# Every second expert weight piece loaded through GpSimd's DMA queue in place of SyncE's

### What does this kernel compute?

```
logits = xt @ router_w + router_b
top_logit, top_idx = lax.top_k(logits, 2)
top_w = softmax(top_logit)
# for each block of rows of one expert e:
h = silu(xb @ wg[e]) * (xb @ wu[e])     # wg, wu: 1024 x 2816
y = (h @ wd[e]) * w[:, None]            # wd: 2816 x 1024
out = zeros.at[row_tok].add(y)
```

### What does the change do?

From job 2 on, the pieces with odd i (16 of the 33 of a job) are issued by GpSimd, in its own program, on the same condition as before. They signal a semaphore of their own for each slot, `pool_in`, and `home` counts each slot's loads by queue. SyncE's loop skips them.

```diff
+def POOL_LOADS(J, i):
+    return J > 1 and i % 2 == 1
+
+
 def home(J, i):
 
     if isinstance(J, int):
-        r, s = divmod(J * FFP + i, SLOTS)
-        return s, 16 * (r + 1 + (STREAM // RING if s < RING else 0))
+        m = J * FFP + i
+        s = m % SLOTS
+        mine = POOL_LOADS(J, i)
+        r = sum(POOL_LOADS(*divmod(o, FFP)) == mine for o in range(s, m, SLOTS))
+        return s, 16 * (r + 1 + (STREAM // RING if s < RING and not mine else 0))
     s = i % RING
-    loads = len(range(s, NJ * FFP, SLOTS))
+    loads = sum(not POOL_LOADS(*divmod(o, FFP)) for o in range(s, NJ * FFP, SLOTS))
...
         raw_in = [sem(f"raw_in{s}") for s in range(SLOTS)]
+        pool_in = [sem(f"pool_in{s}") for s in range(SLOTS)]
...
             for m in range(NJ * FFP):
                 s = m % SLOTS
+                if POOL_LOADS(*divmod(m, FFP)):
+                    continue
...
                     job_tables()
+                    pool.wait_ge(order_rdy, 1)
+                    for J in range(2, NJ):
+                        base = pool.value_load(jobs_i[0:1, J:J + 1], min_val=0, max_val=(NE - 1) * FFP)
+                        for i in range(FFP):
+                            if not POOL_LOADS(J, i):
+                                continue
+                            s = home(J, i)[0]
+                            kind, n, before = piece_of(J * FFP + i - SLOTS)
+                            if kind == "W":
+                                pool.wait_ge(lo_rdy, 2 * (STREAM + n * FFP + before + 1))
+                            else:
+                                pool.wait_ge(freed, n * FFP + before + 1)
+                            pool.dma_start(piece_slot(s), W[bass.ds(base + (STREAM + i), 1)].rearrange("a p n -> (a p) n")
+                                           ).then_inc(pool_in[s], 16)
                     pool.wait_ge(freed, LAST_SPARE + (NJ // 2 - 1) * FFP + 1)
...
-                    pe.wait_ge(raw_in[slot], there)
+                    pe.wait_ge(pool_in[slot] if isinstance(J, int) and POOL_LOADS(J, i) else raw_in[slot], there)
...
                 if h == 0:
-                    act.wait_ge(raw_in[home(J, i)[0]], home(J, i)[1])
+                    s, there = home(J, i)
+                    act.wait_ge(pool_in[s] if POOL_LOADS(J, i) else raw_in[s], there)
```

### What does the profiler show before the change?

The page is one execution under the profiler, slowest core; times in us unless marked ns, Lnnn a source line. Parts: engine busy times, 40 slices in busy tenths (PEclk is TensorE's granted clock), DMA queues, the critical chain, the costliest instruction groups (busy, mean ns, idle before and its releaser), DMA issues.

```text
span 1044.8 us, 15370 instructions
## 1 busy us (share of the span) xinstructions
PE 1022.4 (98%) x6055; PEld 781.7 (75%) x6055; DVE 644.1 (62%) x874; ACT 531.7 (51%) x809; POOL 84.9 (8%) x93
## 2 busy tenths in 40 slices
PE   8999999999999999999999999999999999999995
PEld 7987888888799888876657787557877566878652
DVE  6888545545677979981039894119986107988103
ACT  4685443444358667771047773018775116777102
POOL 0002000000100049920000000000000000000001
PEclk8999999999999999999999999999999999999998
DMA  9935655454353549998999999999999999999994
GB/s 371 416 108 190 273 188 192 182 201 161 121 201 111 201 191 378 362 358 343 421 421 421 421 422 418 421 422 421 420 421 420 420 421 421 421 420 422 417 421 181
DMA packets 48155, 343.26 MB, mean 329 GB/s; under 512 B 5376, under 2 KB 5504, under 8 KB 6864
## 3 DMA queue, kind: packets, MB, share of 16 engines
q1 hardware_dynamic: 46656, 336.09, 80.2%
q0 software_dynamic: 992, 5.56, 1.5%
q10 hardware_dynamic: 432, 0.59, 0.2%
HBM read 341.17 MB, written 1.05 MB: 328 GB/s over the span
## 4 chain that ended last, share of the span: by engine, by line
PE 94%; DVE 3%; DMA 1%; ACT 1%; issue 0%; POOL 0%; POOLq 0%; SPq 0%
PE bank L896 15%; PE bank L588 14%; PE bank L590 14%; PE bank L589 14%; PE bank L887 7%; PE bank L755 7%; PE bank L761 7%; PE bank L758 7%; PE bank L849 1%; PE bank L776 1%; PE bank L978 1%; PE bank L582 1%; DVE wlo L1387 1%; PE bank L856 1%; DVE wlo L1694 1%; DMA x<-x_d 1%
## 5 line engine op out<-in xcount | busy, mean ns | idle before, releaser
L1694 DVE TENSOR_TENSOR wlo<-raw,whi 128x1024 fp32r<-128x1024 f32 x228 | 269.5, 1234 | 28.6 <-ACT whi L1261 28.2
L590 PE MATMUL bank<-whi,al 128*128 128x512 f32 (+1 forms) x624 | 234.2, 375 | 0.0
L1261 ACT ACTIVATE whi<-raw 128x1024 fp32r<-128x1024 f32 x228 | 224.7, 1051 | 0.0
L1387 DVE TENSOR_TENSOR wlo<-raw,whi 128x1024 fp32r<-128x1024 f32 x110 | 130.7, 1221 | 25.3 <-ACT whi L1076 24.4
L588 PE MATMUL bank<-whi,xgh 128*128 128x512 f32 x352 | 142.4, 404 | 0.0
L1745 DVE TENSOR_TENSOR he<-he,bank 128x128 f32<-128x128 f32 x44 | 12.7, 288 | 205.2 <-ACT he L1319 205.2
L589 PE MATMUL bank<-wlo,xgh 128*128 128x512 f32 x352 | 137.3, 390 | 0.0
L590 PEld LDWEIGHTS bank<-whi,al 128*128 128x128 f32 x624 | 118.2, 189 | 22.0
L896 PE MATMUL bank<-raw,xg 128*64 128x256 f32 x1136 | 130.3, 380 | 0.0
L1076 ACT ACTIVATE whi<-raw 128x1024 fp32r<-128x1024 f32 x114 | 115.7, 1057 | 27.0 <-PE bank L590 17.4
L896 PEld LDWEIGHTS bank<-raw,xg 128*64 128x64 f32 x1136 | 79.5, 137 | 37.2 <-issue 1.4
(11 more groups left out here) (299 smaller groups left out, 1363.7 us busy)
## 6 DMA issues: line engine op xcount, KB each, us to landing
raw<-W SPq DMA_DIRECT2D x278, 1024.0 KB, 13.8
spare<-W SPq DMA_DIRECT2D x20, 1024.0 KB, 15.5
xT<-W SPq DMA_DIRECT2D x20, 1024.0 KB, 15.8
scr<-gb_d POOLq DMA_DIRECT2D x3, 1024.0 KB, 5.1
x<-x_d SPq DMA_DIRECT2D x2, 512.0 KB, 5.7
raw<-W SPq DMA_DIRECT2D x2, 512.0 KB, 6.0
scr<-wbd_d POOLq DMA_DIRECT2D x2, 512.0 KB, 6.4
spare<-gb_d POOLq DMA_DIRECT2D x1, 1024.0 KB, 7.8
```

Source lines behind the costliest of these rows:

```text
L590: return nc.tensor.matmul(out, sl, mh, start=False, stop=last, skip_group_check=True)
L1261: nc.scalar.activation(whi[:, q % SPLIT, h * HW:(h + 1) * HW], piece_slot(home(J, i)[0])[:, h * HW:(h + 1) * HW], ACT.Copy).then_inc(hi_rd ...
L1387: V.tensor_tensor(wlo[:, p % SPLIT, h * HW:(h + 1) * HW], raw[:, p % RING, h * HW:(h + 1) * HW], whi[:, p % SPLIT, h * HW:(h + 1) * HW].bi ...
L1694: V.tensor_tensor(wlo[:, q % SPLIT, h * HW:(h + 1) * HW], piece_slot(home(J, i)[0])[:, h * HW:(h + 1) * HW], whi[:, q % SPLIT, h * HW:(h + ...
```

### How fast was the old version?

| what | before |
|---|---|
| median of 3 runs | 1046.46 us (1046.42 to 1048.75) |
| span of the profiled execution | 1044.8 us |
| TensorE matmul busy | 1022.4 us, 98% of the span |
| VectorE / ScalarE / GpSimd busy | 644.1 / 531.7 / 84.9 us |
| chain that ended last | TensorE 94%, VectorE 3%, DMA 1%, ScalarE 1% |
| SyncE's queue (hardware-made descriptors) | 336.09 MB, 80.2% of 16 engines' span |
| GpSimd's queue (software-made descriptors) | 5.56 MB, 1.5% |
| a piece into `raw`, issue to landing (median) | 13.8 us |
| a 1 MB load of GpSimd's queue, issue to landing | 5.1 us (`scr`), 7.8 us (`spare`, at the end) |

### What did the forecast say?

The prediction took TensorE and the DMA engines, both full, as overlapping limits. It added 1.5 us for changed landing order to 1046.5 us, giving 1048.0 us, with a range of 1045.5 to 1056.0 us.

### Did it help?

New time over old: 1.0059, so slower.

| what | before | after |
|---|---|---|
| median | 1046.49 us (1046.42 to 1048.75, 4 runs) | 1053.33 us (1051.15 to 1054.76, 4 runs) |
| ratio | | 1.0059, 95% interval 1.0047 to 1.0070 |
| span of the profiled execution | 1044.8 us | 1051.5 us |

A forecast was written before the change was run, and what follows sets the result against it.

The forecast's parts named there:

- a lower rate of software-made loads: On the 96 moved pieces, software-made descriptors might lower the DMA engines' rate; 4% would cost 9.6 us, giving 1056 us.
- the sum: Whole kernel: 1046.5 us before plus 1.5 us for the changed landing order gives 1048.0 us.
- No gap to fill: Where the change acts, TensorE and DMA engines are full (share 1.01, 421 GB/s), so a second issuer fills nothing.
- Up to 2 us for the change of order: At the last job's end, the last but one piece lands up to 2.49 us later, costing 0 to 2.0 us.
- 0.46 us to win from a quicker stream: Before the last down step, TensorE waits 0.46 us for its piece, all that a quicker stream could return.
- removes no byte and no matmul: Across the kernel, the change only moves 96 of the last 198 pieces to a second queue on the same engines.

### Why was the prediction right in its range and wrong in its reason?

The time, 1053.33 us, lies in the range given, 1045.5 to 1056.0 us, but 5.3 us above the time given, 1048.0 us, and slower by over 0.3% (chance 0.42) was held less likely than within 0.3% (0.52). That the range held the measured time is luck: its upper end was there for a lower rate of software-made loads, which did not occur, and without it the sum would have ended at 1046.5 + 2.0 = 1048.5 us. What filled the gap was a cost that the prediction did not have.

- **The main cause.** GpSimd's closing drain grew from 2.86 to 10.70 us. Counted from the end of GpSimd's last addition, it went from 0.8 to 8.7 us, ended 5.5 us behind SyncE's arrival at the closing barrier, and held the kernel's end back by that. With 96 software-made loads added and one drain put behind the last of them, where TensorE still computes, the kernel took 1046.87 us against 1046.54 us of the kernel before (ratio 1.0007, 0.9998 to 1.0017). With all weights left on SyncE's queue and 96 loads of 1 KB added in layer 0, the closing drain was again 8.7 us behind the last addition. So the drain is the cost; which queue the weights travel in is not.
- **No gap to fill: right.** That the engines were full, so that a second issuer gains nothing, held: 421 GB/s before and after in the stretches compared, and TensorE busy throughout.
- **Up to 2 us for the change of order: the delay came, the cost did not.** With two queues the last but one piece was to land up to 2.49 us later, with 0.5 us of slack; the sum held 1.5 us for it. It landed at 1025.50 us before and at 1027.87 us after, 1.35 us later beyond the run's common shift of 1.02 us. But it was used at 1027.35 us before, so it had 1.85 us of slack, and TensorE's last steps follow each other in the same 5.31 us: no cost. The slack was mis-sized because one piece's time, 2.49 us, was counted back from the last down step, and the last two landings were 3.70 us apart (GpSimd's 1 MB load of the norm's parameters, issued at 1022.66 us and landed at 1030.43 us, was under way beside them).
- **0.46 us to win from a quicker stream: a misreading.** TensorE's gap of 0.46 us ahead of the last down step was read as its wait for the last piece. After the change the gap is 0.46 us again, and no load stands behind it.
- **The strongest way to a slower end, a lower rate of software-made loads: did not occur.** GpSimd's queue took 24.6% of the engines' span for 106.23 MB, 0.232% a MB, and SyncE's 56.2% for 235.42 MB, 0.239% a MB. With all pieces from job 2 on loaded by GpSimd, the rate was still 421 GB/s. It had been priced at a rate 4% lower on the 96 moved pieces, 9.6 us; no row gave the 4%.
- **The step that failed** is the sum itself: "removes no byte and no matmul", then only the stream's rate and order. It followed the loads to their landing, and not what the issuing engine still does at its program's end; that cost 5.5 us. The trace before had the row, a drain of 2.86 us on GpSimd beside 0.013 us on SyncE, with 2.2 us of slack behind it, but it stands in no list of busy times.
- **1.0 us of the profiled run's 6.7 us** is not the change's by any sign: it arose at 290 us, where TensorE's granted clock was 0.89 in place of 1.00 over 15 us, 230 us ahead of the first load moved. Why the clock fell in that execution stays open; it also fell there in the profiled run with 48 loads moved, and not in the one with all of them moved.

### What carries over to other kernels?

Count what an engine issues through the software-made queue, and look at that engine's drain on the program's closing line, against the moment at which the output has landed: in this kernel each of up to 105 loads lengthened it by 0.082 us, for loads of 1 MB and of 1 KB, however long ago they were. The 9 of the kernel before hid behind the output's landing (2.8 us here); 105 did not. Where such loads are wanted, let GpSimd drain once behind the last of them, if it has nothing else to do for some 11 us; with that drain the 96 loads cost nothing that shows in this stream (1046.87 us against 1046.54 us).

### What did the runs show of the hardware?

- From the end of GpSimd's last work to the end of its drain: 0.8 us with 9 loads issued, 4.8 us with 57, 8.7 us with 105 (of 1 MB, and also with 96 of 1 KB), 0.1 us with none since the last drain, and 8.1 us with 207, each from one profiled run. Up to 105 it grows in proportion to the number, and with 207 it is no longer. What the drain does for each load, and what ends the growth, stays open; bytes moved and age were ruled out, and so was the number of packets: 144 for a load of 1 MB and 32 for one of 1 KB (13,824 and 3,072 more in GpSimd's queue for 96 loads).
- The Trainium skill, "VectorE: DVE Perf Modes", section "The DRAIN you can't avoid", says that the drains which the runtime puts around a kernel take some 12 ns each, constant, on all five engines. The drains in these traces all stand at lines of the kernel's own file, and the figure holds for some of them only: at the program's start they took 7 to 10 ns on four engines and 167 ns on GpSimd, at its end 13 ns on SyncE, and on GpSimd 2,856 ns before and 10,700 ns after.
- Two queues, one made by hardware and one by software, shared the sixteen engines with the total unchanged at 421 GB/s, and the pieces of both came in time.
- The Trainium skill, "DMA: Bandwidth & Descriptors", section "SWDGE vs HWDGE vs iDMA", says that the two kinds feed different queues inside each DMA engine and that it takes turns between them; the unchanged total and the missing waits agree with that, but would also fit another way of sharing.
